# The order of the row blocks inside a head pair of stick-breaking attention

### What is the reference?

```
for each block of 128 queries (bi = 0 .. 7), for each head:
    z = q . k * scale
    causal = key_pos < q_pos                       # strictly
    log_1m_beta = where(causal, log_sigmoid(-z), 0)
    tail = reverse cumsum of log_1m_beta, shifted by one key
    weights = where(causal, exp(log_sigmoid(z) + tail), 0)
    out = weights . v
```

### What was edited?

A table `ORDER` says which query block has its turn as `u // 2`. Everything that was derived from `u // 2` (widths, groups, the query columns, the row block of the output) is now derived from `ORDER[u // 2]`. The units of a pair have 5, 5, 4, 4, 6, 6, 3, 3, 7, 7, 2, 2, 8, 8, 1, 1 blocks of keys. The work of every unit, the buffers, the waits and the places of the projection and of the weights' splits stay as they are.

```diff
--- before.py
+++ after.py
@@ -336,11 +336,12 @@
 def attend(nc, k, w_in, h_hi, h_lo, v_all, attn):
 
 
+    ORDER = [4, 3, 5, 2, 6, 1, 7, 0]
     UNITS = 2 * TT
     USES = 2 + UNITS
-    groups = [(u, g) for u in range(UNITS) for g in range((u // 2) // 4 + 1)]
+    groups = [(u, g) for u in range(UNITS) for g in range(ORDER[u // 2] // 4 + 1)]
     first_group = {u: next(n for n, (v, _) in enumerate(groups) if v == u) for u in range(UNITS)}
-    n_groups = {u: (u // 2) // 4 + 1 for u in range(UNITS)}
+    n_groups = {u: ORDER[u // 2] // 4 + 1 for u in range(UNITS)}
     G = len(groups)
     WT = 4
     BETA = 4
@@ -420,7 +421,7 @@
                                          ACT.Copy).then_inc(v_hi_ok, 1)
 
                     def sigmoids(u):
-                        w = (u // 2 + 1) * P
+                        w = (ORDER[u // 2] + 1) * P
                         v = u - BETA
                         ahead = first_group[v % UNITS] + n_groups[v % UNITS] - (0 if v >= 0 else G)
                         act.wait_ge(tp_full, G * hp + TP_AHEAD + ahead)
@@ -434,7 +435,7 @@
 
                         for g in range(n_groups[u]):
                             n = first_group[u] + g
-                            wk = min(4, u // 2 + 1 - 4 * g) * P
+                            wk = min(4, ORDER[u // 2] + 1 - 4 * g) * P
                             act.wait_ge(tp_full, G * hp + TP_AHEAD + n + 1)
                             act.wait_ge(av_group, G * hp + AV_AHEAD + n - WT + 1)
                             nc.scalar.activation(wT[n % WT][:, 0:wk // P, 0, :],
@@ -474,7 +475,7 @@
 
                 def body(hp, last):
                     for u in range(UNITS):
-                        i = u // 2
+                        i = ORDER[u // 2]
                         pool.wait_ge(wide_free, USES * hp + 2 + 2 + u + 1)
                         pool.sem_inc(pool_turn, 1)
                         for tile, fill in ((stay[u % 2][:, T - P:T], 1.0),
@@ -515,7 +516,7 @@
 
                         for g in range(n_groups[u]):
                             n = first_group[u] + g
-                            nk = min(4, u // 2 + 1 - 4 * g)
+                            nk = min(4, ORDER[u // 2] + 1 - 4 * g)
                             dve.wait_ge(wt_hi_ok, G * hp + n + 1)
                             nc.vector.tensor_tensor(wT[n % WT][:, 0:nk, 1, :],
                                                     tp[n % 2][:, 0:nk * P].rearrange("p (b t) -> p b t", t=P),
@@ -532,11 +533,11 @@
 
                     def take(u):
                         dve.wait_ge(fold_full, UNITS * hp + u + 1)
-                        nc.vector.tensor_copy(attn[:, u // 2, bass.ds(hp * P + (u % 2) * HD, HD)],
+                        nc.vector.tensor_copy(attn[:, ORDER[u // 2], bass.ds(hp * P + (u % 2) * HD, HD)],
                                               av[u % 2][:, 2 * P:2 * P + HD]).then_inc(av_read, 1)
 
                     for u in range(UNITS):
-                        w = (u // 2 + 1) * P
+                        w = (ORDER[u // 2] + 1) * P
                         chain = stay[u % 2][:, T - w:T][:, ::-1]
                         dve.wait_ge(mask_ok, 2 * UNITS * hp + 2 * u + 1)
                         nc.vector.tensor_tensor_scan(chain, chain, chain, 1.0, ALU.mult, ALU.bypass).then_inc(scan_ok, 1)
@@ -589,7 +590,7 @@
                     pe.wait_ge(wide_free, USES * hp + 2 + 2)
 
                     def scores(u):
-                        i, h = divmod(u, 2)
+                        i, h = ORDER[u // 2], u % 2
                         w = (i + 1) * P
                         pe.wait_ge(wide_free, USES * hp + 2 + u + 1)
                         for a in range(0, w, HALF):
@@ -605,14 +606,14 @@
                             n = first_group[u] + g
                             if n >= 2:
                                 pe.wait_ge(tp_read, G * hp + n - 1)
-                            for kb in range(4 * g, min(4 * g + 4, u // 2 + 1)):
+                            for kb in range(4 * g, min(4 * g + 4, ORDER[u // 2] + 1)):
                                 ins = nc.tensor.transpose(tp[n % 2][:, (kb % 4) * P:(kb % 4 + 1) * P],
                                                           beta[u % BETA][:, kb * P:(kb + 1) * P], k["ident"][:])
                             ins.then_inc(tp_full, 1)
 
                     def values(u):
 
-                        i, h = divmod(u, 2)
+                        i, h = ORDER[u // 2], u % 2
                         if u >= 2:
                             pe.wait_ge(av_read, UNITS * hp + u - 1)
                         if u == 0:
```

### What did one profiled run look like?

How to read it: one execution, slowest core, us unless ns; L and a number is a source line. 1 busy time by engine, 2 the same in 40 slices (tenths; PEclk the granted TensorE clock), 3 DMA queues, 4 the chain that set the end, 5 groups by cost and what they waited for, 6 DMA issues and landing times. The chain is left out here.

```text
span 2341.8 us, 41760 instructions
## 1 busy us (share of the span) xinstructions
PE 2207.5 (94%) x14022; PEld 1907.5 (81%) x14023; DVE 1719.5 (73%) x2055; ACT 1394.1 (60%) x1840; POOL 692.8 (30%) x599
## 2 busy tenths in 40 slices
PE   7979999979689999999999999999999999999993
PEld 5757778758548899898998888999898998888992
DVE  4228667754457799887997778899887998777892
ACT  5124443331136687686876666887686776666862
POOL 0011211100013344343443333453343533333430
PEclk9977687689769999999999999999999999999997
DMA  4010000040268799988997778999898998777964
GB/s 139 10 36 19 18 0 0 1 164 37 99 217 272 237 303 315 284 264 263 305 307 237 239 249 278 277 326 304 279 276 265 309 297 276 239 246 244 287 218 165
DMA packets 371789, 486.15 MB, mean 208 GB/s; under 512 B 12192, under 2 KB 287136, under 8 KB 371712
## 3 DMA queue, kind: packets, MB, share of 16 engines
q1 hardware_dynamic: 358112, 438.75, 57.7%
q0 software_dynamic: 13632, 46.80, 7.7%
HBM read 450.65 MB, written 34.87 MB: 207 GB/s over the span
## 5 line engine op out<-in xcount | busy, mean ns | idle before, releaser
L1434 PE MATMUL mm<-x_s,w_hi 128*128 128x320 f32 (+1 forms) x4096 | 1023.7, 343 | 13.6 <-DVE pieces L1336 8.8
L1436 PE MATMUL mm<-x_s,w_lo 128*128 128x160 f32 (+1 forms) x4096 | 941.3, 230 | 0.0
L1434 PEld LDWEIGHTS mm<-x_s,w_hi 128*128 128x128 f32 x4096 | 772.6, 189 | 24.3 <-DVE pieces L1336 11.3
L1436 PEld LDWEIGHTS mm<-x_s,w_lo 128*128 128x128 f32 x4096 | 785.3, 192 | 1.2
L1294 DVE TENSOR_TENSOR w_lo<-raw,w_hi 128x2048 fp32r<-128x2048 f32 x192 | 439.6, 2289 | 120.6 <-ACT w_hi L1207 109.0
L1294 DVE TENSOR_TENSOR w_lo<-x,w_hi 128x2048 fp32r<-128x2048 f32 x192 | 439.1, 2294 | 119.9 <-ACT w_hi L1207 112.7
L1207 ACT ACTIVATE w_hi<-x 128x2048 fp32r<-128x2048 f32 x192 | 365.9, 1916 | 136.6 <-PE mm L1461 126.8
L1207 ACT ACTIVATE w_hi<-raw 128x2048 fp32r<-128x2048 f32 x192 | 367.2, 1913 | 7.9 <-PEq L871 7.5
L1172 POOL TENSOR_TENSOR pieces<-pieces 128x320 f32<-128x320 f32 x128 | 286.1, 2235 | 182.7 <-ACT pieces L1262 182.7
L1146 POOL DMA_INDIRECT acc_rows<-x,idx_cur x64 | 109.9, 1718 | 657.0 <-ACT x L1238 647.3
L1227 ACT ACTIVATE half<-mm,b_gu 128x160 f32<-128x160 f32 x512 | 185.5, 385 | 128.7 <-PE mm L1436 128.7
(11 more groups left out here) (233 smaller groups left out, 3218.5 us busy)
## 6 DMA issues: line engine op xcount, KB each, us to landing
raw<-in_w_gate_up SPq DMA_DIRECT2D x160, 1024.0 KB, 6.0
x<-in_w_gate_up SPq DMA_DIRECT2D x96, 1024.0 KB, 7.2
x<-in_w_down SPq DMA_DIRECT2D x96, 1024.0 KB, 5.8
raw<-in_w_down SPq DMA_DIRECT2D x32, 1024.0 KB, 5.0
h_rows<-H SPq DMA_DIRECT2D x9, 512.0 KB, 2.6
acc_rows<-x POOLq DMA_DIRECT2D x9, 512.0 KB, 2.9
X<-in_x SPq DMA_DIRECT2D x8, 512.0 KB, 7.0
w_qk<-in_w_in SPq DMA_DIRECT2D x8, 512.0 KB, 4.8
```

Of the source, the lines that this page charges most:

```text
L1434: nc.tensor.matmul(dst[:, :, 0:width], hi_[:, ko, m * P:(m + 1) * P], x_s[:, ko, :, 0:width], start=ko == 0, stop=False)
L1436: ins = nc.tensor.matmul(dst[:, 0, 0:width], lo_[:, ko, m * P:(m + 1) * P], x_s[:, ko, 0, 0:width], start=False, stop=ko == KO - 1)
```

### How long did it take before?

| | |
|---|---|
| time, median of 3 | 2344.69 us |
| profiled execution, its own time | 2343.53 us |
| span of its profile | 2341.8 us |
| mean granted TensorE clock | 0.93 |
| TensorE matmul busy | 2207.5 us (94%) |
| VectorE busy | 1719.5 us (73%) |
| ScalarE busy | 1394.1 us (60%) |
| GpSimd busy | 692.8 us (30%) |

### Faster or slower?

The kernel now needs 1.6% more time.

The mixed order (units of 5, 5, 4, 4, 6, 6, 3, 3, 7, 7, 2, 2, 8, 8, 1, 1 blocks of keys) takes 2382.93 us (median of four runs, 2378.83 to 2384.88) against 2345.73 us for the rising order (four runs, 2340.6 to 2347.01): a ratio of 1.0163, 95% interval 1.0147 to 1.0179, or 37 us slower. The forecast was 19 us slower.

What follows compares the result with a forecast made beforehand. It took the attention to cost TensorE's instructions at the granted clock: about 7 us more for each of three pairs followed by a projection, some 2 us back in the last, +19 on 2344.7, so 2364 us, range 2340 to 2392.

Steps and rivals of the forecast that it cites:

- The units of 8 in the open: Pair's end: only one-block units' VectorE work lies beside the projection; the units of 8 cost about 5 us new per pair.
- Small units among large ones give back 2 us: Inside a pair: small units among large ones have their waits filled, giving back perhaps 2 us per pair.
- The start with 5 blocks: Pair's start: it fills slower with 5 blocks than with 1, perhaps 1 us per pair.
- The units of 7 at the low clock: Middle of a pair: the units of 7 probably still meet the low clock, 3.7 us more per pair.
- TensorE enters the projection at the low clock: Pair's end: TensorE, starved for 10 us by the units of 8, may enter the projection at low clock; no separate size.
- The last pair gains 2 us: Last pair, with no projection after it: the shorter drain gives back some 2 us.
- The rival: a denser start keeps the clock at full: Through each pair: full clock speeds units of 4 to 6 blocks; about 2325 us; chance of faster 0.17.

### Why the prediction had the direction right and the size wrong

The forecast was 2364 us, 19 us more, with 2340 to 2392 as its range; measured were 2382.9 us, 37 more. The time lies in the range, and slower was right, but the sum of its terms is half of what came. (Its terms for a pair, +3.7, -2, +5 and +1, make 7.7 us and not 7, which would have given 21 us in all.) It put about 7 us on each of the first three pairs and -2 on the last; measured were 8.6, 13.6, 13.3 and +5.2. The steps that failed are those on small units among large ones and on the last pair, both wrong in sign; the others were mis-sized. A unit is one block of query rows of one head, with 1 to 8 blocks of keys; the mixed order is the one of this change.

**The main cause** is that the order of the row blocks decides beside what VectorE's work lies and how long VectorE and TensorE wait for each other. In the second pair the stretch of units ahead of the projection grew from 57.2 to 72.9 us: 9.2 us more of VectorE's work in it, 8.1 of them taken from beside the projections (12.31 us there before, 4.20 after), and 6.5 us more of VectorE sitting idle. TensorE's idle time there rose as well, from 4.4 to 14.0 us. The stretch of the projections gave back 2.1 us. Tried one at a time, the one-block unit last in an otherwise rising order made the kernel 0.70% slower, the mixed middle alone 0.56%, the five-block unit first alone 0.56%; the whole change, 1.63%.

- *The units of 8 in the open, +5 us a pair.* Right in mechanism, too small. With the one-block unit last alone the kernel took 2361.3 us against 2343.3; its second pair grew by 8.9 us less 2.1 given back, so 6.8, and the first three pairs by 6.5 on average. Yet with only the last two blocks of the mixed order exchanged, so that the units of 8 were again beside the projection, the kernel still took 2373.1 us: this is one part of three, not most of the loss.
- *Small units among large ones give back 2 us.* This step failed, in sign. The mixed middle alone took 2353.6 us, 10 more: 1.4, 3.5 and 4.0 us in the first three pairs where 2 were to be gained, with 2.8 us more idle time of VectorE in the second. The engines work off their lists in program order: TensorE makes the scores of unit u + 2 ahead of the transposes of u, and VectorE does the scan of u ahead of the low parts of u - 1. With equal neighbours these fit; with a large one beside a small one, one engine waits, then the other. That reading fits the waits of the second pair: TensorE's for VectorE at the transposes went from 0.9 to 5.9 us with the mixed middle alone and to 10.8 in the whole change, VectorE's for masks from 6.4 to 7.5 and 9.1 us. No run changed the order of issue itself.
- *The start with 5 blocks, +1 us a pair.* Too small. That block first, alone, took 2355.3 us against 2342.3, and 3.1 to 3.7 us more in each of the first three pairs. The first scan came 0.8 to 2.5 us later in them; the rest is open, and a lower clock (0.58 against 0.61 in the second pair) may have a share.
- *The units of 7 at the low clock, +3.7 us a pair.* They did meet the clock of 0.50, but the mean of the second pair's unit stretch only went from 0.61 to 0.58, worth at most about 3 us by an estimate from these numbers. With spare matmuls that held it at 1.00 and 0.95 in most of the second pair the two orders were still 36.8 us apart; of the 14.2 us between them in that part of the pair 9.9 stayed. No run shows this term by itself. Reading TensorE's unbroken busy time as the limit led here; what changed is where VectorE's work lies and how long both engines wait.
- *TensorE enters the projection at the low clock.* It did not in the mixed order: the clock was back at 1.00, and the second pair's projection of queries took 10.9 us as before. It did with only the last two blocks of the mixed order exchanged: there the clock over the second pair's projections was 0.96 and their stretch took 29.0 us in place of 28.0.
- *The last pair gains 2 us.* This step failed in sign too: it lost 5.2 (70.0 to 75.2 us). The shorter drain gave little, 0.5 us with the one-block unit last alone, while the five-block unit first alone cost 6.4 us in this pair and the mixed middle alone 2.1.
- *The rival: a denser start keeps the clock at full, about 2325 us.* It did not: the mean clock of the four unit stretches was 0.60, 0.58, 0.56 and 0.58, against 0.59, 0.61, 0.59 and 0.66 before.

The Trainium skill, "Perfetto Trace Analysis", section "Optimization Strategy", says that where the most-contended engine changes over time, interleaving the regimes may help. The traces agree for one kind: the rising order interleaves VectorE's largest units with TensorE's projection, and breaking that up moved 8.1 us of the second pair's VectorE work into the open. Evening out the sizes inside the pair is another matter: mixing the middle alone cost 0.56%.

For the clock, the Trainium skill, "TensorE: Matmul & The Clock Gate", section "Part 1: The HAM clock gate (the "warmup" mystery)", says that idleness puts the array to 1.2 GHz and activity brings 2.4 GHz back. The trace agrees on the first: when TensorE fell to 1.29 of 4 us busy between 216 and 220 us, the granted clock went from 1.00 to a mean of 0.70 and then 0.50 (mixed order, first pair):

```profile
212.00:216.00 4.00, 4.00 (x25) 2.95 (x24) 2.12 (x7) 2.22 (x3) 0.54 (x2) 1.00 0.00 0
216.00:220.00 4.00, 1.29 (x8) 1.02 (x8) 3.88 (x4) 2.21 (x3) 1.43 (x2) 0.70 0.00 0
220.00:224.00 4.00, 3.18 (x15) 2.77 (x13) 3.84 (x6) 1.53 (x4) 1.31 (x2) 0.50 0.00 0
```

On the second it agrees only in part: in the middle of the rising order's first pair TensorE shows as busy for all of the 3 us from 204 to 207, and the clock is 0.50.

What stays open, beside the rest of the slow start: how much of VectorE's added waiting comes from the weights' splits, which now stand beside units of 6 and 3 blocks in place of 3 and 4; they were not moved. In the first pair one is seen ahead of a mask (timeline of the kernel after):

```profile
183.71 1.26 POOL L473 TENSOR_TENSOR wq_lo<-w_qk,wq_hi 128x512 fp32r<-128x512 f32 x1 [4.68 <-ACT wq_hi L404]
...
184.93 0.29 POOL L483 TENSOR_SCALAR_AFFINE_SELECT stay<-stay 128x128 f32<-128x128 f32 x1
...
185.25 1.82 DVE L543 TENSOR_TENSOR_SCAN stay<-stay 128x768 f32<-128x768 f32 x1 [2.27 <-POOL stay L483]
```

The second scan of 6 blocks waited 2.27 us for a mask that stood behind a split of 1.26 us on GpSimd.

### What carries over to other kernels?

Where a software pipeline ends in work of another engine (here the next projection), put last the units with the most work for the engine that would otherwise be exposed, and start with the smallest; here one small unit last cost 0.70% and a larger one first 0.56%. Order units so that neighbours are alike when every engine works in program order: evening out sizes by alternating them looks like balance, and here it made the engines wait in turn. Before booking a change against an engine that is "always busy", look at the busy and the idle time of every engine in the stretch in question, and then change one part of the order at a time. Here the idle time of both VectorE (10.3 to 16.8 us) and TensorE (4.4 to 14.0 us) grew in the second pair, and it took runs with a single block moved to tell the parts apart.

### What did the runs show that was not expected?

In the rising order, the clock held at 1.00 by spare matmuls left the stretch from first scan to projection as it was: 53.0 us, against 52.4 at a mean clock of 0.58. That stretch of the kernel before:

```profile
250.10:302.50 52.40, 51.26 (x195) 40.49 (x194) 43.62 (x82) 26.22 (x51) 13.34 (x33) 0.58 0.08 20
```

This does not show that the low clock costs nothing: the spare matmuls alone kept TensorE busy for 18.4 of these 53.0 us, and whether the stretch would be shorter at full clock without them no run shows.

And three small moves of one kind (a block at the end, one at the start, the middle mixed) cost nearly what they cost together.
